# Part of one expert's weights in a tile of its own, in space taken from the DMA descriptor scratch

## What was changed

The scratch for descriptors is set to 4096 bytes per partition. A new tile `sixth_expert` of 3 x 1024 floats per partition holds the second half of w3 and the whole w2 of place 6, so no part of place 6 is in the ring any more. A function `load_ahead_rest` loads it: in layer 0 before the wait for the attention, in layer 1 while the second mixer runs. The ring's list of units has two empty units before place 28, so that the number of units per layer stays 84; SyncE passes over them with `skip`, which adds to the semaphore that a load would have raised. TensorE waits for all six loads of place 6 together.

```diff
--- before.py
+++ after.py
@@ -52,7 +52,15 @@
 EARLY = (4, 5)
 AGAIN = (10, 11)
 AHEAD = 6
-MOE = [(e, n) for e in range(NE) if e not in EARLY + AGAIN for n in range(3) if (e, n) != (AHEAD, 0)] + [None]
+TURNED = NE - 4
+
+
+def units_of(places):
+
+    return [(e, n) for e in places if e not in EARLY + AGAIN + (AHEAD,) for n in range(3)]
+
+
+MOE = units_of(range(TURNED)) + [None, None] + units_of(range(TURNED, NE)) + [None]
 MOE_UNITS = len(MOE)
 UV = 2 * A_WIDTH
 QKV = EVEN_IN - UV
@@ -248,6 +256,7 @@
         rows = sb("slot_one_hot", 2, NT, 2 * SLOTS, dt=bf16)
         numbers = sb("slot_numbers", 2, NT, 3, dt=bf16)
         low_numbers = sb("low_slot_numbers", NT, 3, dt=bf16)
+        ahead_rest = sb("sixth_expert", 3 * D)
         ps = ctx.enter_context(nc.psum_tensor("psum", [P, 8, 512], f32))
 
         ident = con[:, C_ID:C_ID + P]
@@ -509,10 +518,19 @@
 
             def load_expert(l, mine, e, n):
 
-                tile = ring[:, moe_unit(l, e, n) % RING, :]
-                if (e, n) == (AHEAD, 1):
-                    return load_half(l, mine, 1, 1, tile[:, 0:D])
-                return load_matrix(l, mine, n, tile)
+                return load_matrix(l, mine, n, ring[:, moe_unit(l, e, n) % RING, :])
+
+            def load_ahead_rest(l):
+
+                if l:
+                    sp.wait_ge(S["down_done"], AHEAD + 1)
+                load_half(l, block_of(AHEAD), 1, 1, ahead_rest[:, 0:D]).then_inc(S["early3_in"], 16)
+                load_matrix(l, block_of(AHEAD), 2, ahead_rest[:, D:]).then_inc(S["early3_in"], 16)
+
+            def skip(l, unit):
+
+                taken(l, unit - RING)
+                sp.sem_inc(ring_full[(U_MOE[l] + unit) % RING], 16)
 
             def block_of(e):
 
@@ -533,6 +551,8 @@
                     first = first[6:8] + first[0:3] + first[5:6] + first[8:] + first[3:5]
                 for u, n in first:
                     if (u, n) == ((2, 0) if l else (2, 2)):
+                        if l == 0:
+                            load_ahead_rest(l)
                         sp.wait_ge(S["att_ready"], len(MIX0))
                         if l:
                             sp.wait_ge(S["up_done"], AHEAD + 1)
@@ -570,8 +590,8 @@
                 sp.wait_ge(S["gathered"], l * NE + 2)
                 load_half(l, block_of(five), 1, 1, early[five][1][1]).then_inc(S["early2_in"], 16)
                 load_matrix(l, block_of(five), 2, early[five][2][0]).then_inc(S["early2_in"], 16)
-                for e in range(five + 1, five + 5):
-                    for n in range(1 if e == AHEAD else 0, 3):
+                for e in range(AHEAD + 1, five + 5):
+                    for n in range(3):
                         taken(l, MOE.index((e, n)) - RING)
                         load_expert(l, block_of(e), e, n).then_inc(arrives(e, n), 16)
                 sp.wait_ge(S["order_ready"], l + 1)
@@ -589,6 +609,9 @@
                 sp.wait_ge(S["down_done"], l * NE + five + 1)
                 load_matrix(l, mine, 2, early[five][2][0]).then_inc(S["early2_in"], 16)
                 for e in range(AGAIN[1] + 1, NE):
+                    if e == TURNED:
+                        for n in range(2):
+                            skip(l, MOE.index((e, 0)) - 2 + n)
                     mine = in_turn(l, block_of(e))
                     for n in range(3):
                         if MOE.index((e, n)) == MOE.index((HEAD - 1, 0)) + RING:
@@ -597,9 +620,7 @@
                         taken(l, MOE.index((e, n)) - RING)
                         load_expert(l, mine, e, n).then_inc(arrives(e, n), 16)
                 if l == 0:
-                    skipped = len(MOE) - 1
-                    taken(l, skipped - RING)
-                    sp.sem_inc(ring_full[(U_MOE[l] + skipped) % RING], 16)
+                    skip(l, len(MOE) - 1)
 
             def overflow(l):
 
@@ -704,6 +725,7 @@
             sp.wait_ge(S["cache_in"], 32)
             for tile, at in ADA_PIECES:
                 sp.dma_start(tile, ada[2, :, 2 * SLOT + at:2 * SLOT + at + tile.shape[1]]).then_inc(S["cache_in"], 16)
+            load_ahead_rest(1)
             sp.wait_ge(S["e_in_psum"], LAST_KV + 1)
             for k in (0, 1, 3, 4, 5, 6, 7):
                 buf = k if k < 2 else (k - 3) % 2
@@ -988,10 +1010,9 @@
                         return early[early_tile(e)][n]
                     if (e, n) == (AHEAD, 0):
                         return w1_ahead
-                    tile = ring[:, moe_unit(l, e, n) % RING, :]
-                    if (e, n) == (AHEAD, 1):
-                        return tokens_gone, tile[:, 0:D]
-                    return tile
+                    if e == AHEAD:
+                        return (tokens_gone, ahead_rest[:, 0:D]) if n == 1 else ahead_rest[:, D:]
+                    return ring[:, moe_unit(l, e, n) % RING, :]
 
                 def filled(e, n):
 
@@ -1002,9 +1023,9 @@
                         else:
                             pe.wait_ge(S["early2_in"], 64 * turns)
                         return
-                    if e == AHEAD and n < 2:
-                        pe.wait_ge(S["early3_in"], 64 * (l + 1))
-                    if (e, n) != (AHEAD, 0):
+                    if e == AHEAD:
+                        pe.wait_ge(S["early3_in"], 96 * (l + 1))
+                    else:
                         unit = moe_unit(l, e, n)
                         pe.wait_ge(ring_full[unit % RING], 16 * (unit // RING + 1))
 
@@ -2983,7 +3004,7 @@
     import concourse.bacc as bacc
     from concourse.bass_utils import run_bass_kernel_spmd
 
-    nc = bacc.Bacc("TRN2", target_bir_lowering=False, num_devices=1)
+    nc = bacc.Bacc("TRN2", target_bir_lowering=False, num_devices=1, dynamic_dma_scratch_size=4096)
     x = {k: np.asarray(v) for k, v in inputs.items()}
     arrays = {"in_" + k: np.ascontiguousarray(v) for k, v in x.items() if k not in _PACKED}
     arrays["in_shape_constants"] = shape_constants()
```

## The computation

```python
def hier_moe(h, p):                      # 32 experts of width 256, each token uses two of one group of 8
    ...
    gate = (gmask[:, :, None] * pg_sel[:, None, None] * w_grp[:, None, :]).reshape(-1, N_EXPERTS)
    h1 = jnp.einsum('td,edf->tef', t, p['w1'])
    h3 = jnp.einsum('td,edf->tef', t, p['w3'])
    hh = jax.nn.silu(h1) * h3 * gate[:, :, None].astype(t.dtype)
    return jnp.einsum('tef,efd->td', hh, p['w2']).reshape(bn, n, d)

def trunk_layer(x, cond, p, mixer, rope, ctx):
    sh1, sc1, g1, sh2, sc2, g2 = adaln(cond, p['w_ada'], p['b_ada'])
    h = rms_norm(x, p['g_norm1']) * (1 + sc1) + sh1
    y, state = mixer(h, p, rope, ctx)
    x = x + g1 * y
    h = rms_norm(x, p['g_norm2']) * (1 + sc2) + sh2
    x = x + g2 * hier_moe(h, p)
    return x, state
```

## The kernel as it stood

| | |
|---|---|
| Time, median of 3 runs | 973.18 us (969.82 to 973.9) |
| Span of the profiled execution | 967.3 us |
| TensorE (PE) busy | 893.2 us, 92% of the span |
| GpSimd (POOL) busy | 119.5 us, 12% |
| Chain that ended last | PE 69%, DMA 17%, DVE 9% |
| Bytes moved by DMA | 316.77 MB, mean 327 GB/s |
| Of them by GpSimd's software queue | 22.94 MB |
| Ring load of an expert's w1 or w3 | 108 of 1024 KB, 19.7 us from issue to landing |
| Scatter of an expert's result | 64, 6.8 us from issue to landing |

### One profiled run, no edit

The page is one execution under the profiler, slowest core; times in us unless marked ns, Lnnn a source line. Parts: engine busy times, 40 slices in busy tenths (PEclk is TensorE's granted clock), DMA queues, the critical chain, the costliest instruction groups (busy, mean ns, idle before and its releaser), DMA issues.

```text
span 967.3 us, 14526 instructions
## 1 busy us (share of the span) xinstructions
PE 893.2 (92%) x5487; PEld 495.3 (51%) x5487; DVE 425.5 (44%) x1231; ACT 233.5 (24%) x599; POOL 119.5 (12%) x129
## 2 busy tenths in 40 slices
PE   6999999999999999889899988999989999998891
PEld 3345447456555554444366554555655555554440
DVE  3112486446522443221474566663764225322216
ACT  4020144111111111111244455443211111111110
POOL 1000000100222221211100000001002122221210
PEclk9999999999999999999999999999999999998997
DMA  9999799749999999998770039607599999999975
GB/s 372 398 413 416 293 421 418 283 150 361 362 416 419 402 418 417 418 417 325 301 273 7 0 104 352 252 1 237 213 420 415 416 418 409 417 415 418 415 294 204
DMA packets 61765, 316.77 MB, mean 327 GB/s; under 512 B 12674, under 2 KB 14210, under 8 KB 31736
## 3 DMA queue, kind: packets, MB, share of 16 engines
q1 hardware_dynamic: 46864, 287.51, 73.5%
q0 software_dynamic: 12816, 22.94, 6.8%
q10 hardware_dynamic: 2016, 5.39, 1.5%
HBM read 310.64 MB, written 26.49 MB: 349 GB/s over the span
## 4 chain that ended last, share of the span: by engine, by line
PE 69%; DMA 17%; DVE 9%; ACT 2%; issue 2%; SPq 1%; ACTq 0%; POOLq 0%; DVEq 0%
PE psum L963 18%; DMA ring<-in_l_w 12%; PE psum L976 10%; PE psum L1218 6%; PE psum L899 3%; PE psum L912 3%; PE psum L943 2%; PE psum L1350 2%; PE psum L1341 2%; DMA ring<-in_l_w_ada 2%; DMA scratch<-expert_rows 2%; PE psum L746 2%; PE psum L1382 2%; PE psum L969 2%; PE psum L1444 1%
## 5 line engine op out<-in xcount | busy, mean ns | idle before, releaser
L963 PE MATMUL psum<-ring,scratch 128*64 128x256 f32 x1744 | 204.9, 385 | 18.4 <-DMA ring<-in_l_w 17.5
L963 PEld LDWEIGHTS psum<-ring,scratch 128*64 128x64 f32 x1744 | 130.9, 138 | 77.8 <-issue 29.9
L2395 DVE TENSOR_TENSOR scratch<-scratch,psum 64x256 f32<-64x256 f32 x64 | 27.2, 425 | 281.5 <-ACT scratch L1637 281.4
L976 PE MATMUL psum<-ring,scratch 128*64 128x512 f32 x464 | 112.2, 604 | 2.6 <-ACT scratch L1641 1.7
L2894 POOL DMA_INDIRECT expert_rows<-scratch,slot_rows x64 | 64.3, 1005 | 341.0 <-ACT scratch L1651 333.1
L1637 ACT ACTIVATE scratch<-psum 64x256 f32<-64x256 f32 x64 | 24.1, 376 | 242.7 <-PE psum L963 242.7
L1651 ACT COPY scratch<-psum 128x512 f32<-128x512 f32 x64 | 37.5, 586 | 145.0 <-PE psum L976 145.0
L1218 PE MATMUL psum<-ring,scratch 128*128 128x512 f32 (+1 forms) x168 | 63.5, 533 | 0.0
L976 PEld LDWEIGHTS psum<-ring,scratch 128*64 128x64 f32 x464 | 28.3, 136 | 47.7 <-issue 42.9
L1218 PEld LDWEIGHTS psum<-ring,scratch 128*128 128x128 f32 x168 | 31.1, 190 | 29.7 <-issue 28.7
L2377 DVE COPY scratch<-psum 128x512 f32<-128x512 f32 x64 | 41.4, 686 | 7.8 <-PE psum L925 6.8
(11 more groups left out here) (405 smaller groups left out, 1253.8 us busy)
## 6 DMA issues: line engine op xcount, KB each, us to landing
ring<-in_l_w SPq DMA_DIRECT2D x108, 1024.0 KB, 19.7
ring<-in_l_w_rows SPq DMA_DIRECT2D x56, 1024.0 KB, 18.1
ring<-in_l_w_ada SPq DMA_DIRECT2D x39, 1024.0 KB, 14.1
ring<-in_ada_first SPq DMA_DIRECT2D x8, 1024.0 KB, 15.7
ring<-in_l_w_o SPq DMA_DIRECT2D x8, 1024.0 KB, 18.6
scratch<-expert_rows SPq DMA_DIRECT2D x10, 512.0 KB, 5.1
ring<-in_l_w_in SPq DMA_DIRECT2D x4, 1024.0 KB, 19.6
scale_shift<-gate_rows_hbm POOLq DMA_DIRECT2D x8, 512.0 KB, 10.0
```

The lines of the kernel that those rows point to most:

```text
L963: last = nc.tensor.matmul(ps[64 * n:64 * n + 64, 2 + par, 0:DE], mine[:, k, :], part(w, k * DE, DE), start=k == 0, stop=k == KD - 1)
L976: last = nc.tensor.matmul(ps[64 * n:64 * n + 64, 5 + par, :], hhT[:, par, k, :], part(w2, k * D + n * 512, 512), start=k == 0, stop=k == 1)
```

## Timing with the edit

Faster: a run takes 0.54% less time than it did.

The changed kernel takes 967.11 us (median of 20 runs, 963.15 to 971.1), the kernel before 971.97 us (20 runs, 969.82 to 979.12). The ratio is 0.9946 with a 95% interval of [0.9931, 0.996]: 5.2 us faster, between 3.9 and 6.7 us. The interval lies on both sides of the 0.5% that the forecast had set as its line. The profiled execution has a span of 963.0 us, against 967.3 us before.

A forecast was written before the change was run, and what follows sets the result against it. The prediction took the experts' stages to be bound by the weight stream at about 417 GB/s. Saving 3.8 us in each of two layers, 7.5 us together, with the other effects expected to cost nothing, gave 966 us, between 961 and 972 us.

The forecast's parts named there:

- The stage is bound by the weight stream: Experts' stages: DMA engines busy throughout at 416 to 417 GB/s; TensorE waits for ring tiles 8.4 us (layer 0), 9.1 us (layer 1).
- 1.57 MB less in the stretch are 3.8 us per layer: Experts' stages: one and a half tiles fewer at 416.5 GB/s save 3.8 us of stream per layer, nearly all regained by TensorE.
- 7.5 us: Both layers' experts' stages: the predicted total gain, 2 x 3.8 us of weight stream, nearly all of it regained by TensorE.
- The early loads cost nothing: Before 193 to 206 us (49 GB/s, layer 0) and 509 to 556 us (3 GB/s, layer 1), the moved bytes cost nothing.
- Ten slots near the end still feed a full stream: Near the stage's end: ten ring tiles instead of twelve leave about eight tiles of queue instead of ten, still a full stream.
- the strongest way to the other side: Last places: two idle slots starve the stream, losing 5.0 us per layer against 3.8 won, about 976 us; slower by over 0.5%: 0.10.
- The smaller scratch stays hidden: Descriptor scratch: its smaller size should not show, since GpSimd is busy for 12% of the span.

## Review

### Why the prediction was right, and which step was not

The forecast was 966 us, between 961 and 972, and faster by over 0.5% at 0.64. Measured were 967.11 us and 0.9946 [0.9931, 0.996]. The time and the direction hold; the reason was half wrong, so that the time came out near the forecast is in part luck: a gain that the forecast did not count, from room in the ring, stands where it counted bytes.

**Main cause.** The gain comes from 12 KB per partition more room for prefetched weights: place 6's rest no longer takes two of the ring's twelve slots, so in layer 0 place 7's w1 and w3 start 7 us earlier (239.81 us, not 247.03 us) and the DMA engines are less far behind when the ring is full at place 16. There SyncE can issue place 16's w2 only when place 12 is done; the load before it, place 16's w3, lands 3.05 us after that issue instead of 5.6 us in layer 0, and 4.1 us instead of 9.1 us in layer 1. This time is called the lag below. Layer 0's experts take 228.45 us instead of 231.0 us. With the empty units moved back to before place 7, so that the ring has no more room than before, the kernel with all its other changes took 972.52 us against 972.53 us (ratio 0.9999 [0.9978, 1.002]).

**"The stage is bound by the weight stream": right for its late part only.** TensorE's waits for ring tiles fell from 17.5 to 11.1 us in the profiles. In the changed kernel, leaving out the three tiles of place 20 in each layer took the waits to 2.8 us and the time to 954.91 us, ratio 0.9806, so late bytes count. Leaving out the three tiles of place 7 instead left 11.5 us of waits and 965.54 us, ratio 0.993.

**"1.57 MB less in the stretch are 3.8 us per layer": the step that failed.** The 417 GB/s behind it were read from 350 to 442 us. Place 6's rest is loaded at about 239 us, and from 235 to 255 us the kernel before moved 318 and 287 GB/s: in layer 0 the loads there waited for free slots, not for the stream. With the two loads put back into the stage, and the ring's new room kept, the kernel still took 969.01 us, ratio 0.9957 [0.9933, 0.9981]; the bytes filled that gap (424 GB/s from 245 to 255 us). In the changed kernel the gap stays (290 GB/s). Two later ones, 346 instead of 420 GB/s from 275 to 285 us and 336 instead of 388 from 325 to 335 us, come with the room: with the bytes in the stage they are there too (348 and 349 GB/s). In layer 1 the kernel before had no such gap (411 and 406 GB/s from 715 to 735 us), but there, too, nothing came forward where the bytes had been: of two kernels without the extra room, the one with the bytes in the ring moved 365 GB/s from 725 to 735 us and the one that loads them ahead moved 200. Loading ahead, as against loading in the stage, shortened the lag in layer 0 by 0.7 us (3.8 to 3.05) and left the length of its stage within 0.1 us (228.55 and 228.45); in layer 1 TensorE was held up differently in the two profiles, and the lags of 5.2 and 4.1 us don't compare to a microsecond. Its part in the time is smaller than these runs resolve (0.9946 against 0.9957, with intervals that overlap).

**Why 5.2 us and not 7.5 us.** The forecast was the gain of the bytes, 3.8 us in each of two layers; measured is the gain of the room, 2.6 us in layer 0's stage. What the room gives ends where the ring is full: at place 16 both kernels have twelve tiles loaded or on their way, and whoever is ahead waits there. The waits for the ring of the four profiled kernels without the extra room sum to 15.1 to 17.5 us, on average 15.8 us; the two with it (the change, and the one with the bytes back in the stage) have 11.1 and 11.6 us. The difference of 4.4 us is near the measured gain; the single pair of profiles gave 6.4 us. A part of layer 0's lead was also handed back in this one profile: the chain of work that ended last has TensorE at line 925 (now 947), ahead of layer 1's experts, at 705.99 us instead of 707.64 us, 1.65 us earlier, but the first expert's down projection starts at 725.02 us instead of 725.00 us. The token rows it needs landed only 0.8 us earlier, and TensorE's clock was lower behind the longer wait (below).

**"The early loads cost nothing": right.** In layer 0 they landed by 180.75 us, ahead of a stretch that still moved only 69 GB/s (193 to 206 us); in layer 1 the stretch from 509 to 556 us stayed nearly empty at 4 GB/s.

**"Ten slots near the end still feed a full stream": consistent, and the strongest way to the other side did not come.** The late windows moved 415 and 417 GB/s, and place 29's w3 landed 15.82 us after its issue. With the empty units before place 7 instead of place 28 the kernel took 972.52 us, so what they cost at the end, if anything, is less than what the room brings early.

**"The smaller scratch stays hidden": right.** The kernel before with the scratch of 4096 bytes alone took 971.36 us against 972.46 us, ratio 0.9995 [0.9976, 1.0014]. The Trainium skill (SBUF — State Buffer, section "SBUF size: 192, 224, or 256?") counts 16 KiB per partition as taken by the descriptor scratch; here 12 KiB of them could be used for weights.

### What to carry to other kernels

Before counting bytes taken from a stretch as time, look at the DMA rate at the moment when just these bytes are moved: a stage that streams at its full rate late can wait for buffer room early, and then a buffer slot given earlier is worth more than the bytes. A full rate at that moment does not settle it either: ask whether a later load had a free slot and could have come forward. A full ring caps what can be gained in front of it; in this kernel bytes removed behind that point counted, and bytes removed in front of it came back as standstill. An experiment that gives the room without moving the bytes, and one that moves the bytes without giving the room, part the two.

### What the runs showed of the hardware

The sixteen parts of one load land far apart late in a long stream. Place 29's w3 of the kernel before was issued at 417.29 us; the first of the sixteen steps of its semaphore came at 427.9 us, the eighth at 432.8 us, the last at 441.9 us. Place 16's w2, issued at 326.21 us after a pause in the issues, had its first step at 330.8 us and its last at 334.9 us. The Trainium skill (DMA: Bandwidth & Descriptors, section "Why a DMA increments its semaphore by 16 and not by 1") says that up to 16 engines finish independently and only the full count means that all data has landed; the trace agrees, and shows that TensorE waits for a last part that can come 9 us after the eighth. So a DMA rate of 417 GB/s can hide that some of the sixteen parts are far behind.

TensorE's granted clock fell for a few us after it had stood still. In the changed kernel it had waited 2.7 us for the gathered tokens before 723.13 us; in the window behind this the mean granted clock is 0.83, part of it at the lower of its two levels, 1.2 GHz:

```profile
720.00:730.00 10.00, 7.34 (x42) 3.74 (x40) 6.04 (x24) 1.13 (x3) 0.82 (x1) 0.83 0.99 391
```

and in the chain of waits eight products of the down projection take 2.71 us:

```profile
725.02 2.71 PE psum L998 x8
```

The same products of the kernel before, behind a wait of 1.8 us and at a clock of 1.00, took 1.87 us:

```profile
725.00 1.87 PE psum L976 x8
```
